# Rows of an ada tile multiplied in the middle of the following granule instead of right behind their own

### What does this kernel compute?

```python
m  = (jax.nn.silu(c)     @ w_ada + b_ada).reshape(c.shape[0], 1, N_MOD, D_MODEL)   # w_ada: 1024 x 9216 for each layer
mc = (jax.nn.silu(c_ctx) @ w_ada + b_ada).reshape(1, 1, N_MOD, D_MODEL)
...
def swiglu(u, wi, wo):                       # u: 256 rows of x and 256 of the context, 1024 wide
    g, up = jnp.split(u @ wi, 2, axis=-1)    # FFN_DIM = 2816
    return (jax.nn.silu(g) * up) @ wo

h  = post(h,  swiglu(pre(h,  m,  0, 0), ffn_wi[0], ffn_wo[0]), m,  0, 1, 0.5)
hc = post(hc, swiglu(pre(hc, mc, 0, 0), ffn_wi[0], ffn_wo[0]), mc, 0, 1, 0.5)
```

### What was edited?

In a granule from 2 on, the rows of the tile before (g - 1) are multiplied between the granule's two parts, where the rows of its own tile stood behind both. In the second granule the rows of tile 0 stand before chunk 4 of 8, where they stood ahead of its first chunk (in the second stage: ahead of the first one that had not been done beside granule 0). No operation is added or left out.

```diff
                 last.then_inc(prod.sem, 1)
-                if ada is not None:
-                    ada.rows(pe, 0)
                 for kk in range(len(beside), KD):
+                    if kk == KD // 2 and ada is not None:
+                        ada.rows(pe, 0)
                     last = chunk(1, kk)
                 last.then_inc(prod.sem, 1)
-                if ada is not None:
-                    ada.rows(pe, 1)
 
             def granule(turn, k):
...
                 for part in range(2):
+                    if part and ada is not None:
+                        ada.rows(pe, g - 1)
                     last = multiply(pe, ps[:, 2 * (k % pairs) + part, 0:T],
                                     [((vh[:, kk, part, :], vl[:, kk, part, :]), (uh[:, kk, 0:T], ul[:, kk, 0:T])) for kk in range(KD)])
                 last.then_inc(prod.sem, 1)
-                if ada is not None:
-                    ada.rows(pe, g)
```

### What does the profiler show before the change?

The page is one execution under the profiler, slowest core; times in us unless marked ns, Lnnn a source line. Parts: engine busy times, 40 slices in busy tenths (PEclk is TensorE's granted clock), DMA queues, the critical chain, the costliest instruction groups (busy, mean ns, idle before and its releaser), DMA issues. The chain is left out here.

```text
span 2792.6 us, 38972 instructions
## 1 busy us (share of the span) xinstructions
PE 2635.6 (94%) x16100; PEld 2260.7 (81%) x16100; DVE 1553.3 (56%) x2168; ACT 1186.5 (42%) x1635; POOL 111.4 (4%) x174
## 2 busy tenths in 40 slices
PE   5999999999999998999999989989977899898999
PEld 2777786876677786888886889989966899888998
DVE  5777536454777634322336564457555576565674
ACT  4222226444422224322226455444555565453664
POOL 1111300000011000000200000000000000000000
PEclk8999999999999999999999999999998999898999
DMA  8666532212566523133322234544411455331453
GB/s 291 212 217 219 170 82 85 61 61 83 162 218 221 183 91 103 64 102 109 115 88 79 62 120 161 177 160 155 173 40 48 135 180 181 122 138 61 158 174 120
DMA packets 248076, 375.50 MB, mean 134 GB/s; under 512 B 9820, under 2 KB 188568, under 8 KB 247936
## 3 DMA queue, kind: packets, MB, share of 16 engines
q1 hardware_dynamic: 228592, 300.56, 32.1%
q0 software_dynamic: 18768, 70.85, 8.3%
q10 hardware_dynamic: 576, 2.10, 0.2%
HBM read 372.34 MB, written 1.16 MB: 134 GB/s over the span
## 5 line engine op out<-in xcount | busy, mean ns | idle before, releaser
L492 PE MATMUL ps<-uh,wh 128*128 128x256 f32 (+1 forms) x4128 | 1386.4, 336 | 58.1 <-DVE ul L881 37.9
L493 PE MATMUL ps<-ul,wh 128*128 128x256 f32 (+1 forms) x4128 | 1370.3, 332 | 0.0
L494 PE MATMUL ps<-uh,wl 128*128 128x256 f32 (+1 forms) x4128 | 1369.2, 332 | 0.0
L492 PEld LDWEIGHTS ps<-uh,wh 128*128 128x128 f32 x4128 | 796.0, 193 | 171.3 <-issue 54.6
L494 PEld LDWEIGHTS ps<-uh,wl 128*128 128x128 f32 x4128 | 796.1, 193 | 71.7
L493 PEld LDWEIGHTS ps<-ul,wh 128*128 128x128 f32 x4128 | 796.9, 193 | 68.5 <-issue 0.7
L483 DVE TENSOR_TENSOR wl<-ring,wh 128x2048 fp32r<-128x2048 f32 x210 | 477.4, 2274 | 603.5 <-ACT wh L478 501.6
L478 ACT ACTIVATE wh<-ring 128x2048 fp32r<-128x2048 f32 x156 | 298.4, 1914 | 728.0 <-PE ps L494 724.9
L1098 DVE TENSOR_TENSOR wl<-ring,wh 128x2048 fp32r<-128x2048 f32 x66 | 151.3, 2293 | 306.6 <-ACT uh L1116 281.7
L1095 ACT ACTIVATE wh<-ring 128x2048 fp32r<-128x2048 f32 x66 | 126.4, 1915 | 335.7 <-PE ps L494 335.7
L747 DVE SCALAR_TENSOR_TENSOR arena<-arena,act_c 128x384 f32<-128x384 f32 x420 | 225.7, 611 | 0.0
(11 more groups left out here) (361 smaller groups left out, 2206.8 us busy)
## 6 DMA issues: line engine op xcount, KB each, us to landing
ring<-in_ffn_wi_dram SPq DMA_DIRECT2D x88, 1024.0 KB, 7.5
arena<-in_w_ada_dram POOLq DMA_DIRECT2D x84, 768.0 KB, 4.9
ring<-in_ffn_w_up_dram SPq DMA_DIRECT2D x44, 1024.0 KB, 7.0
ring<-in_ffn_wo_dram SPq DMA_DIRECT2D x20, 2048.0 KB, 7.7
ring<-in_ab_w_in_dram SPq DMA_DIRECT2D x13, 2048.0 KB, 7.6
ring<-in_ffn_w_down_dram SPq DMA_DIRECT2D x10, 2048.0 KB, 7.7
ring<-in_c_w_in_dram SPq DMA_DIRECT2D x6, 2048.0 KB, 8.0
ring<-in_w_in_dram SPq DMA_DIRECT2D x20, 512.0 KB, 5.9
```

Of the source, the lines that this page charges most:

```text
L492: pe.matmul(to, sh, mh, start=start and n == 0, stop=False)
L493: pe.matmul(to, sh, ml, start=False, stop=False)
L494: mm = pe.matmul(to, sl, mh, start=False, stop=stop and last)
```

### How long did it take before?

| what | before |
|---|---|
| time, median of 3 (lowest to highest) | 2792.55 us (2791.62 to 2794.26) |
| the profiled execution, its time beside its span | 2794.35 us, 2792.6 us |
| TensorE matmul busy | 2635.6 us (94%) |
| VectorE busy | 1553.3 us (56%) |
| ScalarE busy | 1186.5 us (42%) |
| ada load, 84 issues of 768 KB, median from issue to landing | 4.9 us |
| load of the up weights, 88 issues of 1024 KB, median from issue to landing | 7.5 us |

### What happened to the run time?

Run time stayed within half a per cent, down by 0.26%.

| | before | after |
|---|---|---|
| time, median of 12 runs each (lowest to highest) | 2792.55 us (2791.59 to 2796.08) | 2785.68 us (2782.15 to 2789.06) |
| ratio to the kernel before, 95% interval | | 0.9974 (0.9966 to 0.9981) |
| the profiled execution, its time beside its span | 2794.35 us, 2792.6 us | 2785.02 us, 2783.2 us |
| TensorE matmul busy | 2635.6 us | 2631.2 us |
| ada load, 84 issues of 768 KB, median from issue to landing | 4.9 us | 5.6 us |

The kernel is 6.9 us shorter by the medians, 0.26%.

The account below looks back on a forecast made before the run. TensorE was taken to bound both ada stages. Gains of 5.4 + 1.4 + 2.0 = 8.8 us, of which 8 were taken, gave a forecast of 2784.5 us, with a range of 2781.5 to 2791.0 us.

Parts of the forecast that it names:

- The hidden wait: TensorE at tile 0 in both ada stages: half of granule 1 done first hides 5.4 of 6.2 us, and all 1.4 us.
- The clock: Behind the first stage's long wait, about 2.8 us of full-speed work were lost to the low clock; 2 us come back.
- I expect no new wait: Rows of later tiles: the fold's last two chunks end near 15 us, rows want them near 17.7; reserve some 2.5 us.
- The fold's own later start: VectorE in later tiles: the fold waits until the middle of a granule, so starts only 1.5 to 2 us later.
- The landing: Second part of a later tile's load: issued near 7.5 us, landing 4.9 us later, so ending near 12.5 us.
- The rival that the prediction named: Second parts collide with 2 MB up weights, land 3.5 us late; 20 granules wait about 1 us each; slower, chance 0.12.
- The sum: Both ada stages: hidden waits of 5.4 and 1.4 us plus 2.0 us of clock give 8.8 us, of which 8 taken.
- Four matmuls that only change places bring nothing there: Ada stages from 107 to 309 us, where TensorE is always busy at full clock: moving the rows gains nothing.

### Why was the prediction right, and where it wasn't?

The main cause of the measured 0.26%: in the kernel before, TensorE stood still for 6.2 us in the first ada stage and 1.4 us in the second, because the rows of the first ada tile came right behind granule 0, while their fold on VectorE had only begun. With the rows half a granule later, TensorE does that half first; the wait at tile 0 measured 0.37 us in the first stage and none in the second. The granted clock, 0.50 for 3.5 us and 0.73 for 4 us behind the long wait before, stayed at 1.00. It is the move of all rows together that keeps this. With only tile 0's rows moved the gain was nil (ratio 1.0005, 0.9996 to 1.0014) and TensorE waited 4.9 us at tile 1; with the rows of tiles 0 and 1 moved it was nil as well (1.0003, 0.9994 to 1.0012) and TensorE waited 4.8 and 5.3 us at tile 2; with only the rows of the tiles from 1 on moved the kernel was longer (1.0014, 1.0005 to 1.0023). With tile 0's fold shortened by 4 us instead (most columns of that tile's sum left out) and nothing moved, the kernel was shorter (0.9988, 0.9979 to 0.9997), though TensorE then waited 2.8 us at tile 1 and the clock fell to 0.60 over the next 4 us.

Point by point:

- *The hidden wait: the matmuls now done first cover 5.4 us of the first stage's wait and all 1.4 us of the second's.* Held. The first wait shrank by 6.2 - 0.37 = 5.85 us, of which 5.4 us are the half granule now done before it. The second wait is gone.
- *The clock: 2 us of the work lost at the low clock come back.* Held, a little small. With the wait filled by 24 matmuls that shorten nothing, the clock stayed at 1.00 instead of 0.50 and the first stage was 2.57 us shorter. Over the whole kernel that run's interval (3.4 us less to 1.7 us more) doesn't resolve it.
- *"I expect no new wait", at the rows of the later tiles, with a reserve of some 2.5 us.* This step failed. VectorE now waits 90.3 us inside 25 folds for the second part of a load, and some of that reaches TensorE: five short waits at later tiles, 1.5 us in the first stage and 1.2 us in the second. The fold's own later start was sized well: VectorE waits for the rows at most 1.4 us, where 1.5 to 2 us were reckoned. The landing was not: 4.9 us were taken, the median of the kernel before, and the moved second parts take 6.5 us in the median, up to 9.2 us. In much of both stages every second one is issued beside a load of weights: the one issued at 104.38 us, 2 us behind such a load, held its fold until 112.3 us, and the next, without weights beside it, held up nothing. The rival that the prediction named, a collision of just these loads, was real, but by the waits of the profiled execution, 2.7 us, it was about a seventh of the 20 us that were put on it.
- *The sum: 5.4 + 1.4 + 2.0 = 8.8 us, of which 8 were taken.* In the first stage -5.4 - 2.6 + 1.5 gives -6.5 us, and the trace shows -6.3 us from the end of tile 0's fold to the stage's end. In the second the 1.4 us less and 1.2 us of new waits would leave almost nothing, and the trace shows -1.0 us. Together that is 7.3 us, against 6.9 us by the medians. The two profiled executions differ by 2 us more than these 7.3 us, and that rest lies outside both distances. The forecast of 8 us came this near partly by luck: it left out 2.7 us of new waits, and against that stood the 0.8 us taken off the sum, a clock worth 0.6 us more, and the second stage's gain, larger than its waits of before.
- *"Four matmuls that only change places bring nothing there", in the granules behind the first.* Only half true. The later tiles' moves bring nothing by themselves and even cost something, but without them the gain of tile 0 is lost to the next tile. The prediction put the whole gain on tile 0 and never asked when tile 1 would be ready. The rows of the kernel before could have told: its first load is there only at 72.5 us and its fold takes 6.0 us, so that TensorE, once it stops losing time at tile 0, reaches tile 1's rows behind granule 1 about 5 us too early.

The second stage gained 1 us, where its waits leave 0.2 us. The likely reason is that the wait itself differs between executions. With tile 0's rows right behind granule 0, TensorE's wait there was 1.4 us in the kernel before, but 2.1 us with the first stage's wait filled by useless matmuls and 2.2 us with only the later rows moved. In the changed kernel TensorE was through with granule 0 at 715.7 us, and the fold of tile 0 ended at 718.0 us; by an estimate from these two rows the wait hidden there was some 2.4 us. Less 1.2 us of new waits this leaves 1.2 us, near the 1.0 us of the trace. What stays open is how often the clock also falls behind that wait in other executions of the kernel before; its profiled execution was at 1.00 there.

### What carries over to other kernels?

A wait at the start of a chain with one buffer is not gone when its first consumer is moved: the next load and the next piece of work start from the same event as before, and the consumer only meets them earlier. Look up when items 1 and 2 are ready as well, and delay every consumer by the same amount if the loop is to stay in step. And a load that is moved into a stretch where another stream fills the DMA engines should be priced by landings beside that stream, not by the median of the quiet ones.

### What did the runs show of the hardware that was not expected?

Whether the clock fell did not follow from the length of TensorE's idle time alone. Behind waits of 4.8 to 6.3 us it was at 0.50 for 3.5 to 4 us each time. Behind shorter waits it went either way. It was at 0.70 over the next 4 us behind 2.0 us (second stage, only tile 0's rows moved), at 0.67 behind 2.2 us (second stage, only the later rows moved) and at 0.60 behind 2.8 us (tile 1 with tile 0's fold shortened). Behind 2.1 us (second stage, with the first stage's wait filled) and 2.3 us (tile 0 with its fold shortened) it stayed at 1.00.

The landing of tile 1's first part did not move when its load was issued earlier. With tile 0's fold shortened by some 4 us the load was issued at 63.15 us and VectorE still got it at 72.2 us; the kernels that issued it between 65.4 and 65.9 us got it at 72.1 to 72.8 us. The DMA engines were full from 64 to 71 us in each of them (share 1.05 to 1.10).
